# Gathering the tokens of two MoE experts in one pass, in every other expert of a diffusion backbone block

### What is the reference?

```python
def _swiglu(t, w_gate_up, w_down):
    gu = t @ w_gate_up
    f = w_down.shape[0]
    return (jax.nn.silu(gu[..., :f]) * gu[..., f:]) @ w_down

def _moe(t, router_w, router_b, w_gate_up, w_down):   # N_EXPERTS = 8, TOP_K = 2, EXPERT_FF = 1408
    logits = (t @ router_w).astype(jnp.float32) + router_b.astype(jnp.float32)
    top_v, top_i = lax.top_k(logits, TOP_K)
    gates = jax.nn.softmax(top_v, axis=-1)
    combine = jnp.sum(jax.nn.one_hot(top_i, N_EXPERTS, dtype=jnp.float32) * gates[..., None], axis=-2)
    y = jnp.zeros_like(t)
    for e in range(N_EXPERTS):
        y = y + combine[:, e:e + 1].astype(t.dtype) * _swiglu(t, w_gate_up[e], w_down[e])
    return y
```

### What does the change do?

One gather serves experts e and e + 1: the moving operand is `pick` of both, 256 columns. Gathers are now made ahead of expert 0 and in experts 1, 3 and 5. Each is in two rounds through the four banks, behind items 18 and 21, the second round behind ScalarE's copies of the first. `xg_hi` holds both experts; `xg_lo` lies in a part of `h_lo` that is free by then. The loop over experts takes two in each turn, and the scatter reads its flag ahead of its wait.

```diff
-GATHER_AT = 18
+GATHER_AT = (18, 21)
...
-        xg_hi = place("xg_hi", [P, KC, P], f32r)
-        xg_lo = place("xg_lo", [P, KC, P], f32r)
+        xg_hi = place("xg_hi", [P, KC, 2 * P], f32r)
+        xg_lo = h_lo[:, :, TL:T]
...
-        GATHERS = ((tok_hi, xg_hi, 0), (tok_lo, xg_lo, 0), (tok_hi, xg_hi, 4), (tok_lo, xg_lo, 4))
+        GATHERS = tuple(g for k in range(0, KC, 2) for g in ((tok_hi, xg_hi, k), (tok_lo, xg_lo, k)))
...
-                act.copy(dst[:, kc:kc + 4, :], B[j][:, :].rearrange("p (k n) -> p k n", k=4)).then_inc(mo["xg"], 1)
+                act.copy(dst[:, kc:kc + 2, :], B[j % 4][:, :].rearrange("p (k n) -> p k n", k=2)).then_inc(mo["xg"], 1)
...
-                    if 0 <= s - 1 - GATHER_AT < 4 and not last:
-                        xg_copy(e * 4 + 4, s - 1 - GATHER_AT)
+                    for r in range(2):
+                        if 1 <= s - GATHER_AT[r] <= 2 and gathers:
+                            for j in range(2):
+                                xg_copy(e * 4 + 4, 4 * r + 2 * (s - GATHER_AT[r] - 1) + j)
...
-            for j in range(4):
+            for j in range(8):
                 xg_copy(0, j)
             m_split(0, 2)
-            expert(0, True, False)
-            with act.Fori(1, NEXP - 1) as e:
-                expert(e, False, False)
-            expert(NEXP - 1, False, True)
+            expert(0, True, False, False)
+            with act.Fori(1, NEXP - 2, 2) as e:
+                expert(e, False, False, True)
+                expert(e + 1, False, False, False)
+            expert(NEXP - 1, False, True, False)
...
-            picks(0, 1)
+            picks(0, 2)
...
-            picks(1, NEXP)
+            picks(2, NEXP)
...
-            def gather(e):
-
-                for j, (src, _, c0) in enumerate(GATHERS):
-                    for kc in range(4):
+            def gather(e, r):
+
+                if r:
+                    pe.wait_ge(mo["xg"], e * 4 + 4)
+                for j in range(4):
+                    src, _, c0 = GATHERS[4 * r + j]
+                    for kc in range(2):
                         for t in range(2):
-                            last = mm(B[j][:, kc * P:(kc + 1) * P], src[:, t, (c0 + kc) * P:(c0 + kc + 1) * P],
-                                      pick[:, e, TL + t * P:TL + (t + 1) * P] if isinstance(e, int) else
-                                      pick[:, bass.ds(e, 1), TL + t * P:TL + (t + 1) * P], t == 0, t == 1)
+                            last = mm(B[j][:, kc * TL:(kc + 1) * TL].rearrange("p (e n) -> p e n", e=2),
+                                      src[:, t, (c0 + kc) * P:(c0 + kc + 1) * P],
+                                      pick[:, bass.ds(e, 2), TL + t * P:TL + (t + 1) * P], t == 0, t == 1)
                     last.then_inc(mo["gathered"], 1)
...
             def scatter(e):
 
+                over = pe.value_load(wide[0:1, bass.ds(e, 1)], min_val=0, max_val=1)
                 pe.wait_ge(mo["y_lo"], e * 4 + 4)
-                with pe.If(pe.value_load(wide[0:1, bass.ds(e, 1)], min_val=0, max_val=1) > 0):
+                with pe.If(over > 0):
...
-                            xh, xl = xg_hi[:, kc, :], xg_lo[:, kc, :]
+                            xh, xl = (x[:, kc, odd * P:(odd + 1) * P] for x in (xg_hi, xg_lo))
...
-                    if s in (0, 2):
-                        pe.wait_ge(mo["xg"], e * 4 + (4 if is_wide else 2 + s))
+                    if s in (0, 3) and not odd:
+                        pe.wait_ge(mo["xg"], e * 4 + (8 if is_wide or s else 6))
...
-                    if s == GATHER_AT and not last:
-                        gather(e + 1)
+                    if s in GATHER_AT and gathers:
+                        gather(e + 1, GATHER_AT.index(s))
...
-            pe.wait_ge(mo["pick"], 2)
-            gather(0)
-            expert(0, True, False)
-            with pe.Fori(1, NEXP - 1) as e:
-                expert(e, False, False)
-            expert(NEXP - 1, False, True)
+            pe.wait_ge(mo["pick"], 4)
+            for r in range(2):
+                gather(0, r)
+            expert(0, True, False, False)
+            with pe.Fori(1, NEXP - 2, 2) as e:
+                expert(e, False, False, True)
+                expert(e + 1, False, False, False)
+            expert(NEXP - 1, False, True, False)
```

More of the change, by code:

```diff
@@ L1084, in m_y_hi, with moe_body @@
                        .then_inc(mo["y_hi"], 1 if is_wide else 2)
-            def moe_body(e, first, last, is_wide):
+            def moe_body(e, first, last, gathers, is_wide):
                 turned_by = TURN_WIDE if is_wide else TURN
@@ L1101, in moe_body, with expert @@
                 m_y_hi(e, 1, is_wide)
-            def expert(e, first, last):
+            def expert(e, first, last, gathers):
                 with act.If(act.value_load(wide[0:1, bass.ds(e, 1)], min_val=0, max_val=1) > 0):
-                    moe_body(e, first, last, True)
+                    moe_body(e, first, last, gathers, True)
                 with act.Else():
-                    moe_body(e, first, last, False)
+                    moe_body(e, first, last, gathers, False)
             act.wait_ge(mo["fits"], 1)
-            for j in range(4):
+            for j in range(8):
                 xg_copy(0, j)
             m_split(0, 2)
-            expert(0, True, False)
-            with act.Fori(1, NEXP - 1) as e:
-                expert(e, False, False)
-            expert(NEXP - 1, False, True)
+            expert(0, True, False, False)
[3 more added lines that the diff above has]
+            expert(NEXP - 1, False, True, False)
             for kc in range(KC):
@@ L2157, in turn_hidden, with moe_up @@
                     last.then_inc(mo["turned"], 1 if is_wide else 2)
-            def moe_up(e, g, k, first, is_wide):
+            def moe_up(e, g, k, first, odd, is_wide):
                 w, slot = M_WIDTHS[g], (4 * g + k // 2) % M_SLOTS
@@ L2215, in turn_picks, with moe_body @@
                     last.then_inc(mo["put_turned"], 1)
-            def moe_body(e, first, last, is_wide):
+            def moe_body(e, first, last, gathers, is_wide):
                 turned_by = TURN_WIDE if is_wide else TURN
+                odd = int(gathers or last)
                 for s, (kind, g, k) in enumerate(M_ITEMS):
-                    if s in (0, 2):
-                        pe.wait_ge(mo["xg"], e * 4 + (4 if is_wide else 2 + s))
+                    if s in (0, 3) and not odd:
+                        pe.wait_ge(mo["xg"], e * 4 + (8 if is_wide or s else 6))
                     pe.wait_ge(mo["w_lo"], e * MI + (M_SLOTS + s + 1))
                     if kind == "up":
-                        moe_up(e, g, k, first, is_wide).then_inc(mo["pe"], 1)
+                        moe_up(e, g, k, first, odd, is_wide).then_inc(mo["pe"], 1)
                     else:
```

### What did one profiled run look like?

How to read it: one execution, slowest core, us unless ns; L and a number is a source line. 1 busy time by engine, 2 the same in 40 slices (tenths; PEclk the granted TensorE clock), 3 DMA queues, 4 the chain that set the end, 5 groups by cost and what they waited for, 6 DMA issues and landing times.

```text
span 1543.1 us, 22502 instructions
## 1 busy us (share of the span) xinstructions
PE 1424.0 (92%) x8299; PEld 1197.1 (78%) x8300; DVE 851.1 (55%) x1204; ACT 699.0 (45%) x1086; POOL 171.1 (11%) x145
## 2 busy tenths in 40 slices
PE   7889999897999999999889987888999999999987
PEld 3667878675888888888676666888998898898886
DVE  0557777544333242333655554357787887886443
ACT  2446565533221121212454444456676676666342
POOL 0012222200321312122012220000000000000000
PEclk9989999998999999999999889679999999999997
DMA  9303433541333243322024336239798889888340
GB/s 360 138 28 135 144 134 125 178 137 48 109 82 90 65 133 108 84 79 99 30 80 137 110 110 201 86 136 322 272 321 310 311 300 327 302 308 306 111 147 29
DMA packets 119671, 252.01 MB, mean 163 GB/s; under 512 B 7968, under 2 KB 81952, under 8 KB 118560
## 3 DMA queue, kind: packets, MB, share of 16 engines
q1 hardware_dynamic: 119584, 250.81, 48.0%
HBM read 249.74 MB, written 1.05 MB: 163 GB/s over the span
## 4 chain that ended last, share of the span: by engine, by line
PE 64%; DVE 14%; DMA 10%; ACT 6%; issue 5%; SPq 0%; ACTq 0%; POOL 0%; DVEq 0%; POOLq 0%
PE bank L1654 62%; DMA m_raw<-in_moe 8%; DVE m_lo L1510 4%; ACT m_hi L1020 2%; DVE pl_lo L1223 1%; DVE sq L1153 1%; DMA ada_raw<-in_ada 1%; PE bank L2010 1%; DMA first_w<-in_ada 1%; DVE nmax L1208 1%; DVE h_lo L1232 1%; DVE mw_lo L1237 1%; PE bank L2086 1%; DVE h_lo L1146 1%; ACT gt_hi L929 0%
## 5 line engine op out<-in xcount | busy, mean ns | idle before, releaser
L1510 DVE TENSOR_TENSOR m_lo<-m_raw,m_hi 128x1536 fp32r<-128x1536 f32 (+1 forms) x192 | 309.8, 1621 | 116.1 <-ACT m_hi L1020 114.3
L1020 ACT CAST m_hi<-m_raw 128x1536 fp32r<-128x1536 f32 (+1 forms) x192 | 263.2, 1374 | 152.0 <-DMA m_raw<-in_moe 80.1
L1654 PE MATMUL bank<-h_hi,w_hi 128*128 128x512 f32 (+1 forms) x544 | 213.3, 392 | 11.1 <-DVE h_lo L1146 11.1
L1654 PE MATMUL bank<-h_lo,w_hi 128*128 128x512 f32 (+1 forms) x544 | 210.1, 386 | 0.0
L1654 PE MATMUL bank<-h_hi,w_lo 128*128 128x512 f32 (+2 forms) x544 | 206.5, 387 | 0.0
L1654 PE MATMUL bank<-m_hi,xg_hi 128*128 128x384 f32 (+1 forms) x448 | 149.9, 335 | 4.5 <-DVE m_lo L1510 4.0
L1654 PE MATMUL bank<-m_lo,xg_hi 128*128 128x384 f32 (+1 forms) x448 | 146.6, 327 | 0.0
L1654 PE MATMUL bank<-m_hi,xg_lo 128*128 128x384 f32 (+1 forms) x448 | 146.5, 327 | 0.0
L1127 DVE TENSOR_TENSOR w_lo<-raw,w_hi 128x2048 fp32r<-128x2048 f32 (+4 forms) x49 | 112.7, 2304 | 50.6 <-ACT w_hi L877 33.4
L1654 PEld LDWEIGHTS bank<-h_hi,w_hi 128*128 128x128 f32 x544 | 103.6, 190 | 38.4 <-issue 11.7
L1654 PEld LDWEIGHTS bank<-h_lo,w_hi 128*128 128x128 f32 x544 | 103.8, 191 | 23.3 <-issue 0.7
(11 more groups left out here) (281 smaller groups left out, 2935.1 us busy)
## 6 DMA issues: line engine op xcount, KB each, us to landing
m_raw<-in_moe SPq DMA_DIRECT2D x144, 768.0 KB, 5.7
ada_raw<-in_ada SPq DMA_DIRECT2D x80, 512.0 KB, 4.5
m_raw<-in_moe SPq DMA_DIRECT2D x48, 512.0 KB, 3.8
raw<-in_ffn_w_gate_up SPq DMA_DIRECT2D x44, 512.0 KB, 4.9
first_w<-in_ada SPq DMA_DIRECT2D x8, 1024.0 KB, 15.9
mw_raw<-in_mla SPq DMA_DIRECT2D x8, 640.0 KB, 7.0
raw<-in_ffn_w_down SPq DMA_DIRECT2D x8, 576.0 KB, 4.5
raw<-in_ffn_w_down SPq DMA_DIRECT2D x12, 384.0 KB, 3.2
```

Source lines behind the costliest of these rows:

```text
L1020: act.copy(m_hi[:, slot, 0:size], m_raw[:, slot, 0:size]).then_inc(mo["w_hi"], 1)
L1510: dve.tensor_tensor(m_lo[:, slot, 0:cut], m_raw[:, slot, 0:cut], m_hi[:, slot, 0:cut].bitcast(f32), ALU.subtract).then_inc(mo["w_lo"], 1)
L1654: return pe.matmul(out_, lhs, rhs, start=start, stop=stop, skip_group_check=True)
```

### What were the times without the change?

| | |
|---|---|
| time, median of 3 runs | 1531.35 us (1529.29 to 1539.78) |
| the profiled execution's own time | 1545.28 us |
| its span | 1543.1 us, granted clock 0.946 |
| busy: PE, DVE, ACT | 1424.0 us, 851.1 us, 699.0 us |
| the chain that ended last | PE 64%, DVE 14%, DMA 10%, ACT 6%, issue 5% |

### Faster or slower?

The kernel now needs 1.8% more time.

| | before | after |
|---|---|---|
| median of 4 runs | 1532.05 us (1529.29 to 1539.78) | 1562.18 us (1561.05 to 1570.26) |
| ratio after to before | | 1.0175, 95% interval 1.0139 to 1.021 |
| span of the profiled execution, granted clock | 1543.1 us, 0.946 | 1560.9 us, 0.933 |

The account below looks back on a forecast made before the run. The prediction took TensorE and the weight loads as nearly balanced in the mixture of experts, with the wide last expert on TensorE. Gains of 3.3 + 1.0 less 1.3 gave 3 us gained: 1528 us, range 1519 to 1536 us.

Parts of the forecast that it names:

- Four gathers of 3.6 us go, 14.4 us of TensorE's work.: Mixture of experts: gathers behind item 18 of experts 0, 2, 4, 6 go, 4 x 3.6 = 14.4 us of TensorE's work.
- Most of that becomes waiting for weights; 1 us comes back in the narrow experts and 3.0 to 3.6 us ahead of the wide one.: Experts 0, 2, 4: weight loads nearly level, 1 us back; gather at 1403 us, on TensorE's chain: 3.0 to 3.6 us.
- The first gather costs 1.3 us more.: Ahead of expert 0: waiting for the first round's last copy (0.59 us), signals and two more picks, 1.3 us on the path.
- The crowded copies are hidden: Last items of one expert: a pair's eight copies take 4.7 us of ScalarE instead of 2.4 us, taken as hidden.
- the way to a slower kernel through them: Experts 1, 3, 5: crowded copies delay casts by 2.4 us each, kernel ends at 1538 us; no chance of its own.
- the rivals: Only one way to a slower kernel was named, the crowded copies, 1538 us; slower by over 1% got 0.05.

### Why was the prediction wrong?

**The main cause of the outcome: the loop body.** The change does not only merge gathers, it makes the loop over experts take two in a turn, and so doubles the code in the loop; the forecast of 1528 us (1519 to 1536 us) has no term for that. This is the step that failed: the cost of the longer loop was put at nothing, without a reason, and added alone it measured 33.6 us. With the loop doubled (and the flag of the scatter read early) and the gather left as it was, the kernel took 1572.6 us against 1539.0 us, 2.0% more (1.6% to 2.4%), as much as the full change costs (1.75%, 1.4% to 2.1%). With the full change kept, the early flag too, and only the code for wide experts taken out of the loop, it took 1534.0 us. What grows is time in which TensorE has nothing to issue at the start of an expert: 32.6 us in five gaps, of 2.6 to 12.7 us, where the kernel before has none between 1030 and 1440 us in the same view; its only such gap, 4.0 us at the entry of the loop, is put down to `m_lo` there. In the second and the third turn 12 and 11 instruction packets of 16 KB are loaded again, 176 to 192 KB, where before none came for 237 us. The Trainium skill, "Runtime: NRT & Kernel Launch", section "Instruction fetch mechanics", gives TensorE an instruction store of 128 KiB, refilled in 16 KiB blocks, and says that a taken branch whose target is outside the current window of two pages stalls for a DMA fetch. The packets of 16 KB and the gaps of this case agree with the blocks and the stall. The window of two pages does not agree: a body of one expert is about half of what the doubled loop loads, some 90 KB (an estimate from the 11 or 12 packets), and such a loop ran for four turns without a single packet. The figure of 128 KiB lies between this body and the doubled one, as the two outcomes ask.

**Why the loss is as large as it is.** From the first matmul of the first gather to the first of the wide last expert, the profiled execution took 413.6 us before (999.6 to 1413.2) and 439.7 us after (997.6 to 1437.3): 26.1 us more. The gaps give 32.6 us, and the gathers that fell away and shorter waits for `m_lo` (14.1 to 11.4 us) take some of it back. Behind this stretch the execution after was 6.3 us shorter (123.6 against 129.9 us), at a granted clock of 0.97 against 0.90. The traces of the four experiments all have 130 us there, with the long loop and without it, so this seems to belong to the one execution rather than to the change. After a gap the granted clock is low, 0.69 in the 5 us behind the longest one, and the weight loads had stopped, at 21 GB/s in those 5 us. How much of the 26.1 us each of these two adds was not isolated. Nor is it shown why a gap lasts as long as 12.7 us: four instruction packets start about then, and each takes 0.9 to 2.1 us.

**"Four gathers of 3.6 us go, 14.4 us of TensorE's work."** Right in the main: 128 matmuls went, and TensorE's busy time fell by 13.7 us, or by 10.7 us where both kernels had short loop code (the code for wide experts left out of the loop). 256 moving columns cost nearly what 128 did, 286 ns against 276 ns as medians in the trace; a gather for two inside an expert took 3.9 us in its two rounds, where one for one took 3.6 us.

**"Most of that becomes waiting for weights; 1 us comes back in the narrow experts and 3.0 to 3.6 us ahead of the wide one."** The mechanism is borne out and the size was not resolved: with short loop code, the new gather and the old one took 1534.0 and 1535.3 us, 1.3 us apart, within the noise. TensorE was busy 10.7 us less and waited 6.3 us more for the low parts of the weights. In one profiled execution each, the stretch up to the wide expert was 2.5 us shorter with the new gather (408.0 against 410.5 us), 2.0 us of it in the narrow expert just ahead of the wide one.

**"The first gather costs 1.3 us more."** It took 9.2 us to the first matmul of expert 0, against 7.4 us before: 1.8 us more, with 0.68 us between the rounds and 1.00 us of waiting behind the second. Right in kind, 0.5 us too small. Part of it is made up soon: at the matmuls of `comb` and `pick`, which come next and wait for VectorE, 0.8 us is left (16.1 against 15.3 us behind the first gather's start).

**"The crowded copies are hidden", and the way to a slower kernel through them.** The forecast named eight copies of ScalarE close together as the strongest danger, 1538 us. With the copies as crowded as in the change but short loop code the kernel took 1534.0 us, and there is no loss. A slower kernel came, but by a way that was not among the rivals.

**ScalarE's own gaps.** The kernel after also shows ScalarE idle for 8.67 and 6.92 us at the starts of the second and third turn. With ScalarE's loop left in single turns and only TensorE's doubled (the gather as before), those are gone and the kernel took 1577.5 us, so they ride along, and no part of the loss can be seen to come from them.

### What carries over to other kernels?

A loop body that holds a branch for each of two cases is counted with both, and unrolling it by two doubles that, though only one case ever runs in the loop: before such a change, look whether the instruction queues are silent through the turns of the loop, and whether they will stay so. When work is taken from an engine that runs level with the weight stream, expect its time to come back as waiting; here, with short loop code on both sides, 10.7 us less of TensorE's work gave 1.3 us between two medians, which can't be told from none. Idle time "issue" at the first instruction of a loop turn, beside more instruction packets, was here the sign of code being loaded. A view can put such a gap down to another engine that ended about then: the 4.0 us at the entry of the loop before stood as a wait for `m_lo` among the matmuls and as issue among the weight loads.

### What did the runs show of the hardware that was not expected?

- A turn of the loop whose code was loaded again cost TensorE 10.7 to 12.8 us of standing still at its start, and 2.6 to 5.1 us more at the start of its second expert. The back branch alone doesn't cost that: with the code for wide experts left out, the same loop of three turns shows no time put down to issue in the view of the matmuls, and its later turns begin with 2.6 and 1.1 us of waiting for `m_lo`.
- 87 or 89 instruction packets in place of 60 are 0.4% of the DMA's time in place of 0.3%. Their cost is in waiting for them, not in bandwidth: q8's total is 1.46 MB in a kernel that reads 250 MB.
- While a gap lasts the other engines fill their stock and stop. The DMA's share fell to 0.06 just after TensorE had begun again, since the slots of the weights are freed only by work that comes later. With only TensorE's loop doubled, so that ScalarE had no gap of its own, it fell to 0.01.
